# The bias of a spatial gate: one two-row product for a PSUM bank instead of two one-row products for each chunk

**Profile.** The page is one execution under the profiler, slowest core; times in us unless marked ns, Lnnn a source line. Parts: engine busy times, 40 slices in busy tenths (PEclk is TensorE's granted clock), DMA queues, the critical chain, the costliest instruction groups (busy, mean ns, idle before and its releaser), DMA issues.

```text
span 2055.3 us, 31254 instructions; the slowest of 8 cores (2034.4 to 2055.3 us)
## 1 busy us (share of the span) xinstructions
PE 1882.0 (92%) x11792; PEld 927.2 (45%) x11792; DVE 865.9 (42%) x1499; ACT 646.1 (31%) x1170; POOL 127.9 (6%) x187
## 2 busy tenths in 40 slices
PE   5599875899899999999989999999989999999996
PEld 2344343455434454544444444445533444444454
DVE  3245432454535124233257667454552423314136
ACT  2456725466521210101121222256642110110115
POOL 2000000001011010000010000100111000000000
PEclk8799977999999999999999999999999999999999
DMA  9734252444593654442052000624556533023004
GB/s 172 154 105 105 58 100 34 67 68 62 80 131 42 94 81 68 67 74 32 1 93 32 1 2 6 103 42 65 77 76 112 80 55 62 1 32 63 1 1 166
DMA packets 114334, 136.92 MB, mean 67 GB/s; under 512 B 8261, under 2 KB 78125, under 8 KB 114157
## 3 DMA queue, kind: packets, MB, share of 16 engines
q0 software_dynamic: 90640, 99.76, 32.9%
q1 hardware_dynamic: 21597, 32.96, 5.8%
q10 hardware_dynamic: 1952, 2.21, 0.3%
HBM read 212.66 MB, written 14.58 MB: 111 GB/s over the span
## 4 chain that ended last, share of the span: by engine, by line
PE 82%; ACT 4%; DVE 4%; DMA 4%; issue 3%; SPq 2%; ACTq 1%; POOL 0%; DVEq 0%; POOLq 0%
PE pb L696 76%; SPq L480 2%; DMA slots<-w_up 2%; PE pb L1126 1%; DVE hA L1845 1%; ACT hA L1390 1%; DMA W<-ck 1%; PE pb L1023 1%; PE pb L926 1%; DMA W<-conv_a_w 1%; PE pb L1146 0%; PE pb L1116 0%; DMA KT<-x_p 0%; DVE W L1925 0%; DVE hA L1907 0%
## 5 line engine op out<-in xcount | busy, mean ns | idle before, releaser
L696 PE MATMUL pb<-hA,slots 128*128 128x512 bf16 x4480 | 994.0, 382 | 24.7 <-DVE hA L1845 7.6
L696 PEld LDWEIGHTS pb<-hA,slots 128*128 128x128 bf16 x4480 | 437.2, 99 | 552.0 <-issue 49.9
L2128 DVE TENSOR_TENSOR W<-W,pb 128x512 bf16<-128x512 f32 x168 | 115.3, 687 | 482.7 <-PE pb L696 482.7
L1656 ACT ACTIVATE W<-pb 128x512 f32<-128x512 f32 x168 | 100.3, 597 | 684.8 <-PE pb L696 684.8
L696 PE MATMUL pb<-W,slots 128*128 128x512 bf16 x1408 | 309.2, 381 | 3.7 <-DVE W L2204 3.7
L2149 DVE TENSOR_TENSOR xT<-xT,pb 128x512 f32<-128x512 f32 x256 | 172.5, 686 | 109.2 <-PE pb L696 108.6
L696 PEld LDWEIGHTS pb<-W,slots 128*128 128x128 bf16 x1408 | 137.1, 98 | 168.4 <-issue 7.8
L1845 DVE SCALAR_TENSOR_TENSOR hA<-xT,prm,W 128x512 bf16<-128x512 f32 x192 | 131.6, 746 | 131.6 <-ACT W L1411 131.6
L1860 DVE TENSOR_TENSOR xT<-xT,pb 128x512 f32<-128x512 f32 x128 | 84.8, 684 | 77.5 <-PE pb L696 77.5
L696 PE MATMUL pb<-slots 128*128 128x512 bf16 x512 | 114.1, 382 | 0.0
L1390 ACT ACTIVATE hA<-xT 128x4096 bf16<-128x4096 f32 x24 | 86.8, 3615 | 14.2 <-DVE xT L1860 11.1
(11 more groups left out here) (281 smaller groups left out, 1460.6 us busy)
## 6 DMA issues: line engine op xcount, KB each, us to landing
W<-ck POOLq DMA_DIRECT2D x32, 512.0 KB, 6.2
W<-cv POOLq DMA_DIRECT2D x32, 512.0 KB, 7.1
slots<-w_gate POOLq DMA_DIRECT2D x12, 768.0 KB, 10.3
slots<-w_up POOLq DMA_DIRECT2D x12, 768.0 KB, 15.4
slots<-w_down POOLq DMA_DIRECT2D x6, 1536.0 KB, 23.5
W<-W SPq DMA_DIRECT2D x96, 67.5 KB, 2.7
slots<-w_in_odd POOLq DMA_DIRECT2D x10, 512.0 KB, 11.4
slots<-wq_x POOLq DMA_DIRECT2D x8, 512.0 KB, 11.1
```

The costliest lines, as they stand in the source:

```text
L696: inst = p.e.matmul(out, lhsT=l, rhs=r, start=start and i == 0, stop=stop and i == n - 1)
L1656: p.e.activation(out=silu_buf(p), in_=bk(("g", l, f, t))[:, :], func=AF.Silu).then_inc(*T.tick("a_silu", (l, f, t), frees=("g", l, f, t)))
L2128: p.e.tensor_tensor(out=act[:, f - g_first(g), t, :], in0=silu_buf(p), in1=bk(("u", l, f, t))[:, :], op=ALU.mult).then_inc(*T.tick("v_act" ...
```

**Old kernel.**

| what | value |
|---|---|
| device time, median of 3 runs | 2058.14 us (lowest 2054.72) |
| profiled execution: time; span of the slowest core | 2056.85 us; 2055.3 us |
| spans of the 8 cores | 2034.4 to 2055.3 us |
| TensorE busy, share of the span | 1882.0 us, 92% |
| VectorE / ScalarE busy | 865.9 us (42%) / 646.1 us (31%) |
| the chain that ended last, by engine | TensorE 82%, ScalarE 4%, VectorE 4%, DMA 4% |
| mean granted clock of TensorE, of full speed | 0.951 to 0.959 by core |
| the gates' starts (core 1) | 1124.55, 1188.29, 1247.26, 1305.96 us |
| the 32 products of 512 columns behind the first gate | 9.42 us |

**Task.**

```python
CHUNK = 128

def _chunk_spatial_gate(u, v, w_s, b_s):
    n, t, h, dh = v.shape
    n_chunks = -(-t // CHUNK)
    pad = n_chunks * CHUNK - t
    vp = jnp.pad(v, ((0, 0), (0, pad), (0, 0), (0, 0))).reshape(n, n_chunks, CHUNK, h, dh)
    mask = jnp.tril(jnp.ones((CHUNK, CHUNK), dtype=bool))
    wm = jnp.where(mask[None], w_s, jnp.zeros_like(w_s))
    s = jnp.einsum('hij,ncjhd->ncihd', wm, vp) + b_s.T[None, None, :, :, None]
    s = s.reshape(n, n_chunks * CHUNK, h, dh)[:, :t]
    return u * s
...
        # odd layer, h = RMSNorm(x)
        p = h @ W['w_in_odd'][i]
        u = p[..., :D_C].reshape(n, t, C_HEADS, C_HEAD_DIM)
        v = _layernorm(p[..., D_C:2 * D_C], W['ln_c_g'][i], W['ln_c_b'][i]).reshape(n, t, C_HEADS, C_HEAD_DIM)
...
        yc = _chunk_spatial_gate(u, v, W['ws_c'][i], W['bs_c'][i]).reshape(n, t, D_C)
        cd, hdn = _causal_dwconv(gc * hd, hist_d[i], W['conv_d_w'][i], None)
        yd = gb * cd
        x = x + jnp.concatenate([yc, yd], axis=-1) @ W['w_out_odd'][i]
```

**Modification.** The two one-row bias products of each chunk are taken out, 32 for a tile. Ahead of the four gate products of a bank stands one product that writes the whole bank: its stationary operand is two rows of ones, its moving operand two rows of 128 bias values (the bf16 part and the remainder), read four times over to make 512 columns. It starts the bank's accumulation, and the four gate products add to it, so a bank has five products in place of twelve. The bias is loaded onto two partitions; VectorE makes the two rows there with four operations in place of three: it puts zero in place of the part that a partition does not hold by scaling with a column of the identity.

```diff
@@ -217,7 +217,7 @@
         ident_b = sbt("ident_b", [128, 128], BF16)
         ones_rms = sbt("ones_rms", [128, 128], BF16)
         ones_ln = sbt("ones_ln", [128, 128], BF16)
-        ones_row = sbt("ones_row", [1, 128], BF16)
+        ones_row = sbt("ones_row", [2, 128], BF16)
         prm = sbt("prm", [128, NPRM], F32)
         eps_t = sbt("eps_t", [128, 1], F32)
         wsT = sbt("wsT", [128, 4, 128], BF16)
@@ -320,7 +320,7 @@
         kvq = [av(W, 34816 + 4096 * i, [128, 8, 256], BF16) for i in range(2)]
         stg1 = av(W, 43072, [128, 2, 256], F32)
         wsf = av(W, 30720, [128, 4, 128], F32)
-        bsF = av(W, 43072, [1, 512], F32)
+        bsF = av(W, 43072, [2, 512], F32)
         std = av(W, 34816, [NS, 2, 512], F32)
         wdrep = av(W, 38912, [NS, 2, 512], F32)
 
@@ -349,8 +349,8 @@
         WC = av(slots, 0, [128, 8, D], BF16)
         gC = av(slots, 16384, [128, 512], F32)
         bC = av(slots, 18432, [128, 512], F32)
-        bsH = av(slots, 20480, [1, 512], BF16)
-        bsL = av(slots, 21504, [1, 512], BF16)
+        bsH = av(slots, 20480, [2, 512], BF16)
+        bs2 = av(slots, 21504, [2, 512], BF16)
         WD = [av(slots, 24576 + 12288 * i, [128, 8, 3, 256], BF16) for i in range(2)]
         Wout_o = av(hA, S3, [128, 8, D], BF16)
         u_sb = av(W, 6144, [128, 4, 512], F32)
@@ -435,7 +435,7 @@
             e.dma_start(out=wsf, in_=ws_c[0].rearrange("h i j -> i h j")).then_inc(*T.land("d_wsf", 0))
             e.dma_start(out=std, in_=st_d[:, :, :]).then_inc(*T.land("d_histd", 0))
             e.dma_start(out=wdrep, in_=conv_d_w[0, 0:2, :].partition_broadcast(NS)).then_inc(*T.land("d_histd", 1))
-            e.dma_start(out=bsF, in_=bs_c[0].rearrange("h i -> (h i)").partition_broadcast(1)).then_inc(*T.land("d_bs", 0))
+            e.dma_start(out=bsF, in_=bs_c[0].rearrange("h i -> (h i)").partition_broadcast(2)).then_inc(*T.land("d_bs", 0))
             p.wait_ge("m_u", (0, len(UNITS) - 1, S))
             e.dma_start(out=gC, in_=ln_c_g[0].partition_broadcast(128)).then_inc(*T.land("d_gc", 0))
             e.dma_start(out=bC, in_=ln_c_b[0].partition_broadcast(128)).then_inc(*T.land("d_gc", 1))
@@ -1264,11 +1264,11 @@
 
             for h in range(4):
                 b = p.bank(("gate", t, h))
+                p.e.matmul(pb[b][:, :].rearrange("p (s i) -> p s i", i=128), lhsT=ones_row[:], rhs=bs2[:, h * 128:(h + 1) * 128].unsqueeze(1).to_broadcast([2, 4, 128]),
+                           start=True, stop=False)
                 for s in range(4):
                     p.wait_ge("v_vb", (t, s))
-                    i = group(p, pb[b][:, s * 128:(s + 1) * 128],
-                              [(vb[:, s, h * 128:(h + 1) * 128], wsT[:, h, :]), (ones_row[0:1, :], bsH[0:1, h * 128:(h + 1) * 128]),
-                               (ones_row[0:1, :], bsL[0:1, h * 128:(h + 1) * 128])])
+                    i = p.e.matmul(pb[b][:, s * 128:(s + 1) * 128], lhsT=vb[:, s, h * 128:(h + 1) * 128], rhs=wsT[:, h, :], start=False, stop=s == 3)
                 i.then_inc(*T.tick("m_gate", (t, h)))
 
 
@@ -1797,12 +1797,15 @@
 
             p.wait_ge("d_bs", 0)
             p.wait_ge("m_u", (0, len(UNITS) - 1, S))
+
             e.tensor_copy(out=bsH, in_=bsF).then_inc(*T.tick("v_const", "bsH"))
             p.wait_ge("v_const", "bsH")
             e.tensor_tensor(out=bsF, in0=bsF, in1=bsH, op=ALU.subtract).then_inc(*T.tick("v_const", "bsF"))
             p.wait_ge("v_const", "bsF")
-            e.tensor_copy(out=bsL, in_=bsF).then_inc(*T.tick("v_const", "bsL"))
-            p.wait_ge("v_const", "bsL")
+            e.tensor_scalar(out=bsH, in0=bsH, scalar1=ident_f[0:2, 0:1], scalar2=None, op0=ALU.mult).then_inc(*T.tick("v_const", "bs0"))
+            p.wait_ge("v_const", "bs0")
+            e.scalar_tensor_tensor(out=bs2, in0=bsF, scalar=ident_f[0:2, 1:2], in1=bsH, op0=ALU.mult, op1=ALU.add).then_inc(*T.tick("v_const", "bs2"))
+            p.wait_ge("v_const", "bs2")
             p.wait_ge("d_w00", 1)
             p.wait_ge("d_gc", 1)
             dve_v(p, 0)
```

**Forecast.** The prediction took TensorE, busy throughout the four gates, as the bound. Shorter gates (14.6 us) plus some 5 us from a higher clock behind them made about 20 of 2057 us: 2038 us expected, between 2030 and 2049.

**Effect.** New time over old: 0.9898, so faster.

The changed kernel takes 2035.01 us (median; lowest 2032.65) against 2055.38 us before. The ratio is 0.9898, with a 95% interval of 0.9883 to 0.9914: about 21 us, 1.0%, faster. The ratio compares only the fast executions of both kernels; the medians also hold a few in which the cores of one die had a lower clock.

What follows compares the result with a forecast made beforehand.

Steps and rivals of the forecast that it cites:

- The price of a small product: In the gates, about 0.12 us per 128-column product at full clock; 0.14 us beside the wide product, so 0.78 us a bank.
- the forecast for the gates: Four gates together 14.6 us shorter: first 8.62 to about 4.9 us, second and third 3.6 and 3.9 less, last 3.4 less.
- the second and third gate would end before the clock fell: Second and third gate: each finishes at about 3.2 us, before its clock falls, saving 3.6 and 3.9 us.
- The forecast of some 5 us from a higher clock behind the gates: Behind each gate, where the clock stays low a little, a shorter gate gives back 1 to 2 us, some 5 in all.
- The cap on the last gate: Last gate: row sums wait for ScalarE's square, so TensorE goes on at about 1310.0 instead of 1313.42, only 3.4 us less.
- The way to a slower kernel: Wide two-row product keeps half clock through 32 products behind each gate: four times 5 us lost, 2063 us; over 2% slower: 0.02.
- VectorE's extra operation on the bias: In VectorE's making of the bias rows: the added operation lies off TensorE's path; no size was given.

**Why the prediction was right, and where its reasons were not.**

The change made the kernel 1.0% faster, 2035.01 us against 2055.38. The forecast was 2038 us, in a range of 2030 to 2049 us, with the odds on a gain under 2%.

**The main cause.** TensorE pauses for about 0.10 us at each change between a product of 128 rows and one of one or two rows. The gate before alternated between the two, 8 changes in each of its 16 banks; the change leaves 2. With only zero rows added to the bias products, so that all had 128 rows, and the same twelve products in the same order, a group of one gate product and two bias products fell from 0.375 to 0.17 us at the full clock and the kernel to 0.9889 of its time (0.9869 to 0.9910), as much as the change gained (0.9898). In the kernel before no row shows these pauses as idle time: TensorE counts as busy throughout a gate, since at the full clock a product of 128 columns is recorded with 0.22 us and the next one starts at most 0.16 us behind its start. With the one-row products merely put behind the four gate products of a bank, a bank fell from 1.50 to 0.87 us and the kernel to 0.9947. Merging the two one-row products without moving them out of the chunks, which removes a third of the products and none of the changes, gave only 0.9989 (0.9979 to 0.9999).

**The sum, term by term.** On the slowest core the stage from the first gate to the cross attention lost 22.0 us. Of the four gates' 16.8 us, six pauses fewer in 16 banks are worth 6 x 16 x 0.104 = 10.0 us; 0.104 us is half of 0.375 less 0.167 us, a group before at the full clock and the group with the zero rows (a gate of 2.68 us has 16). The product for a bank streams 512 columns fewer than twelve small ones, 0.216 us a bank in three gates (32 products of 512 columns take 6.90 us) and twice that in the first, which runs at half clock: 4.3 us. The last three gates before took 21.4 us where 16 groups of 0.375 us would be 6.0 each: 3.4 us to the half clock in them, which is gone. The last gate's wait takes back 1.5 us. That adds up to 16.2 of the 16.8 us. Behind the gates a higher clock gave 5.5 us more, and some 0.3 us was lost again ahead of the later gates. So of the 22.0 us some 10.0 are the pauses themselves and 8.9 a higher clock, in the gates and behind them.

**The price of a small product was the step that failed.** The prediction divided a group of three products by three, took the 0.12 us (at the full clock) as the price of any product of 128 columns, and put 0.14 us, for which no row stands, on each of the four gate products beside the wide one: 0.78 us for the new bank and 3.2 us for the second and third gate. Products of one form stand 0.055 us apart, and the rest of the group was two pauses. The new bank has two of these and took 0.64 us, the gates 2.49 us; the first gate, at half clock, took 4.15 us in place of 4.9.

That the number still came close is in part luck. The old gates were measured and needed no price, so the wrong one entered only through the new banks: 0.7 us too much in each of the first three gates, and nothing in the last, whose end ScalarE sets. That is the whole 2.2 us by which the forecast for the gates, 14.6 us, lay below the measured 16.8. Where a change cuts the count of products and leaves the changes of rows, the same price misleads: with one two-row product for each chunk it gave 0.992 and the pauses gave 0.995, and 0.9989 was measured.

The Trainium skill, "TensorE: Matmul & The Clock Gate", section "Back-to-back issue gap", gives N/2.4 + 2.5 ns at the full clock as the gap of an isolated product of N columns, about 56 ns for 128 and 216 ns for 512, and for a stream of weight loads and products about 81 and 131 ns. The trace agrees with the first pair and not with the second: products of one form, each with its own load, stood 0.055 us apart with 128 columns, and 32 of 512 columns took 6.90 us, 0.216 us each.

A slower load of the weights is not the reason for the pause: the stationary operand of one row was loaded in 98 ns (median), that of 128 rows in 102 ns. By the Trainium skill's section "LDWEIGHTS (loading the stationary operand)" on the same page, a load takes its time by columns and not by rows. That agrees with these two medians. What differs is when the load starts. With zero rows added, a load starts 0.06 us ahead of its product, right behind the start of the product before it; at a change of rows it starts within 0.01 us of its own product, some 0.15 us behind the start of the product before. Whether this late load makes the pause or only goes with it was not tried.

**The clock.** That the second and third gate would end before the clock fell was right: both ran at 1.00, and so did the products behind them, 6.90 us each time, which had taken 9.04 and 8.39 us at 0.76 and 0.82. The forecast of some 5 us from a higher clock behind the gates was right in size (5.5 us).

**The cap on the last gate was right.** The row sums behind it need ScalarE's square, which started only 0.16 us after the gate (1291.04 and 1290.88 us) and took 3.62 us. The prediction had TensorE go on 4.0 us after the gate's start; it did so after 4.03 us, 1.38 us of them idle. TensorE's clock fell in this wait (0.81 over its 1.54 us) and was 0.60 over the 3.54 us behind it.

**The way to a slower kernel did not happen.** It was that the wide but nearly empty two-row product keeps the clock at half through the 32 products behind each gate. Behind the second and third gate the clock was 1.00; behind the first it came back within the stretch (0.85 over 8.09 us). That VectorE's extra operation on the bias (0.60 us) is off TensorE's path was right: it released no wait of TensorE's in the stage.

**What stays open.** The runs do not settle what makes the clock fall. With twelve products ordered by kind, two pauses a bank as in the changed kernel, it fell behind the second gate (0.75 over the next 6.90 us). With zero rows added it fell nowhere behind the last three gates, not even behind the same wait for ScalarE. The runs differ in the rows of the products, in the number of pauses and in the length of the gate, and none of these was tried alone. Nor was a product with a number of rows between 2 and 128, so it stays open from where on the pause comes.

**What to carry to other kernels.**

Where TensorE is the limit, look at the start-to-start distance of its products by form, not at the mean of a mixed group: a short distance between two of one kind and a long one at each change means that the order costs, not the number. A busy share of 100% does not rule this out, as the gates before show (6.76 us of 6.76). Then put products of few rows together, or give all of them 128 rows; the second needed only a taller tile of ones and zeros in two tiles, and gave as much as merging twelve products into five (0.9889 and 0.9898, with overlapping intervals). Before counting a shortened stretch in full, see which other engine starts its own work at the same moment.

**What the hardware showed that was not expected.**

- A change between a product of 128 rows and one of one or two rows costs about 0.10 us at the full clock (half of 0.375 - 0.167) and 0.11 us at half clock (half of 0.54 - 0.32, the groups of the kernel before and of the one with zero rows). In time it hardly differs between the two.
- Products with 127 rows of zeros cost no more than those of one row: both stand about 0.055 us apart at the full clock.
- At each such change the load of the weights starts within 0.01 us of its own product; between products of 128 rows it starts 0.06 us ahead of it.
- Behind the last gate TensorE waits for ScalarE in both cases, 1.38 us in the changed kernel and 1.29 us in the one with zero rows; the granted clock over the row sums and the four small products that follow was 0.60 in the first (3.54 us) and 1.00 in the second (2.16 us).
